# Choosing the first tile's experts inside the prompt's attention, with the kept tensors laid out tile by tile

### Which function is being tuned?

```python
# prompt: mixer A attends to chosen keys, mixer B (latent attention) to all earlier keys
o_p = prompt_mixers(rms_norm(yp, g_norm_mix), ...)      # 512 rows, 8 + 8 heads
x1 = yp + o_p @ w_out
h = rms_norm(x1, g_norm_ffn)
# per tile of 128 rows
q = (xb @ w_peer_q).reshape(128, 8, 2, 64)
s = einsum('thpd,hpnd->thpn', q, peer_sub_keys)         # 2 x 128 keys a head
sv, si = top_k(s, 16)
cand = sv[:, :, 0, :, None] + sv[:, :, 1, None, :]
cv, ci = top_k(cand.reshape(128, 8, 256), 16)
e = si0[ci // 16] * 128 + si1[ci % 16]                  # 128 experts for each row
g = softmax(cv)
act = gelu(einsum('td,thkd->thk', xb, peer_u[e]))
y = x1 + einsum('thk,thkd->td', g * act, peer_v[e])
```

### What does the change do?

The router of the first tile is spread over units 32 to 42 and its choice of experts, both halves, over units 43 to 62 in steps of three or four. To have its input early, the mixing of block 0 is done in units 19 to 26, two matmuls each, and its norm in 28 to 31; the mixing of block 1 moves to 45 to 60. `c0b` is gone from the expert loop. The kept tensors are laid out tile by tile, so that those that are dead by unit 32 give the router its memory. The router's weights come through 3 buffers in place of 6. The ring's first place is now one that attention does not use; the others still wait for the end of the attention, or for `mix_rest`.

```diff
-        TURN_O = {19: 0, 36: 1, 54: 2}
-        MIX = {20: (0, 0, 4), 38: (1, 0, 2)}
-        MIX.update({n: (0, n - 17, n - 16) for n in range(21, 33)})
-        MIX.update({n: (1, n - 37, n - 36) for n in range(39, 53)})
-        MIX_ADD = {33: 0, 53: 1}
-        NORM_0 = (35, 37, 39, 41)
+        TURN_O = {18: 0, 43: 1, 62: 2}
+        MIX = {n: (0, 2 * (n - 19), 2 * (n - 18)) for n in range(19, 27)}
+        MIX.update({n: (1, n - 45, n - 44) for n in range(45, 61)})
+        MIX_ADD = {27: 0, 61: 1}
+        NORM_0 = (28, 29, 30, 31)
+        ROUTE_0 = range(32, 43)
+        CHOOSE_0 = {**{n: 3 for n in range(43, 54)}, **{n: 4 for n in range(54, 62)}, 62: 3}
+        GATE_0 = (54, 62)
...
-        chain_a = [("c0b", 0, 36, MC), ("r1", 38, 54, MR), ...
+        chain_a = [("r1", 38, 54, MR), ...
...
-        w_q0 = [X.view(D), X.view(D), ring[0], ring[1], ring[2], ring[EXTRA + 1]]
+        w_q0 = [Region(OT_AT + 2 * D, OT_AT + 4 * D).view(D), Region(OT_AT + 3 * D, OT_AT + 4 * D).view(D), ring[0]]
...
 @block.gpsimd
-            pool.wait_ge(S["attended"], NU)
-            pool.wait_ge(S["biased"], NU)
-            pool.wait_ge(S["w_used"], KD)
...
-                elif f >= W_OUT_AT:
-                    pool.wait_ge(S["o_up"], 4 + f - W_OUT_AT + 1)
+                elif r < AFTER_AT:
+                    pool.wait_ge(S["w_used"], weights_used("w", 0))
+                elif r == AFTER_AT:
+                    pool.wait_ge(S["attended"], NU)
+                    pool.wait_ge(S["biased"], NU)
+                elif r >= W_OUT_AT:
+                    pool.wait_ge(S["o_up"], 4 + r - W_OUT_AT + 1)
...
 @block.vector
-            choosing = choose_experts(0, 0, PH // 2)
+            def both_halves():
+                for h in range(2):
+                    yield from choose_experts(0, PH // 2 * h, PH // 2 * (h + 1))
+            choosing = both_halves()
...
-                if n >= NU - 2:
-                    for _ in range(8):
-                        next(choosing)
+                for _ in range(CHOOSE_0.get(n, 0)):
+                    next(choosing)
...
-            for _ in range(MC - 16):
-                next(choosing)
...
 first_route on PE
                 for c in range(KD):
-                    pe.wait_ge(S[f"w_q0_in{c // 3}"], 48 if c < 6 else 32)
+                    pe.wait_ge(S[f"w_q0_in{c % 3}"], 16 * (c // 3 + 1))
...
                     last.then_inc(S["w_used"], 1)
-                    if c in (2, 5, 7):
-                        yield
+                    yield
```

### Where does the old version spend its time?

How to read it: one execution, slowest core, us unless ns; L and a number is a source line. 1 busy time by engine, 2 the same in 40 slices (tenths; PEclk the granted TensorE clock), 3 DMA queues, 4 the chain that set the end, 5 groups by cost and what they waited for, 6 DMA issues and landing times.

```text
span 2139.9 us, 26335 instructions
## 1 busy us (share of the span) xinstructions
PE 1697.7 (79%) x8959; PEld 1251.5 (58%) x8959; DVE 1607.2 (75%) x3641; ACT 1006.4 (47%) x1752; POOL 1241.1 (58%) x1251
## 2 busy tenths in 40 slices
PE   8997799865977978997977977957887887764567
PEld 4554565624755756775755765745666665653455
DVE  2464676488898799789796796896989989687541
ACT  2333334304454533565776576753443443243446
POOL 1000000057777777777777676776767777767774
PEclk9998589877987977897989988977997997865668
DMA  6000300169999999999999999997999999999997
GB/s 249 9 8 18 89 1 23 57 267 385 409 408 410 409 389 380 409 374 409 409 409 410 408 408 408 409 376 293 411 394 393 410 412 381 384 409 400 410 409 308
DMA packets 190590, 693.05 MB, mean 324 GB/s; under 512 B 25835, under 2 KB 28278, under 8 KB 187382
## 3 DMA queue, kind: packets, MB, share of 16 engines
q0 software_dynamic: 178608, 674.33, 79.7%
q1 hardware_dynamic: 11846, 17.03, 2.6%
HBM read 687.51 MB, written 3.76 MB: 323 GB/s over the span
## 4 chain that ended last, share of the span: by engine, by line
PE 17%; DVE 17%; DMA 15%; POOL 8%; issue 4%; DVEq 3%; ACT 3%; ACTq 0%
DMA region<-in_peer_v,region 12%; POOL region L668 7%; DVE region L1685 5%; PE ps L2049 4%; PE ps L2242 4%; DVE xall L1696 3%; DVEq L1097 3%; DMA region<-in_peer_u,region 2%; ACT region L1086 1%; PE ps L1999 1%; PE ps L2094 1%; PE ps L2031 1%; PE ps L2066 1%; DVE tables L1685 1%; PE ps L2170 1%
## 5 line engine op out<-in xcount | busy, mean ns | idle before, releaser
L668 POOL DMA_INDIRECT region<-in_peer_u,region x507 | 512.7, 1011 | 603.5 <-DVEq L1097 441.2
L2242 PE MATMUL ps<-ident,region 128*128 128x128 f32 x3312 | 545.3, 321 | 248.5 <-ACT region L1086 216.0
L1685 DVE SCALAR_TENSOR_TENSOR region<-region,h_now 128x1024 f32<-128x1024 f32 x507 | 613.4, 1215 | 162.8 <-DMA region<-in_peer_u,region 152.2
L668 POOL DMA_INDIRECT region<-in_peer_v,region x571 | 577.0, 1011 | 189.0 <-issue 151.7
L1086 ACT ACTIVATE region<-region 128x1024 f32<-128x1024 f32 x414 | 471.8, 1144 | 407.7 <-DMA region<-in_peer_v,region 400.0
L2242 PEld LDWEIGHTS ps<-ident,region 128*128 128x128 f32 x3312 | 458.6, 167 | 343.6 <-ACT region L1086 276.8
L2049 PE MATMUL ps<-w_uk_s,region 128*128 128x512 f32 x544 | 270.6, 622 | 1.3 <-ACT region L946 1.2
L1696 DVE SCALAR_TENSOR_TENSOR xall<-region,xall 128x1024 f32<-128x1024 f32 x157 | 201.8, 1285 | 17.7 <-issue 1.5
L2049 PEld LDWEIGHTS ps<-w_uk_s,region 128*128 128x128 f32 x544 | 97.7, 200 | 73.8 <-issue 70.2
L946 ACT ACTIVATE region<-ps 128x512 f32<-128x512 f32 x136 | 79.8, 587 | 91.3 <-PE ps L2049 86.6
L1685 DVE SCALAR_TENSOR_TENSOR tables<-tables,h_now 128x1024 f32<-128x1024 f32 x69 | 83.9, 1216 | 26.7 <-DMA tables<-in_peer_u,region 24.5
(11 more groups left out here) (413 smaller groups left out, 2782.7 us busy)
## 6 DMA issues: line engine op xcount, KB each, us to landing
region<-in_w_peer_q POOLq DMA_DIRECT2D x31, 512.0 KB, 11.3
region<-in_peer_v,region POOLq DMA_INDIRECT x571, 11.3
region<-in_peer_u,region POOLq DMA_INDIRECT x507, 11.1
region<-in_w_in POOLq DMA_DIRECT2D x8, 882.0 KB, 19.1
region<-in_w_peer_q SPq DMA_DIRECT2D x8, 512.0 KB, 4.4
region<-in_w_out SPq DMA_DIRECT2D x2, 1024.0 KB, 10.9
region<-in_w_out SPq DMA_DIRECT2D x1, 2048.0 KB, 17.0
out_p_y<-xall SPq DMA_DIRECT2D x4, 512.0 KB, 7.1
```

The lines of the kernel that those rows point to most:

```text
L668: pool.indirect_dma_start(ring[r][:], None, table, bass.IndirectOffsetOnAxis(ap=experts[:, t, n:n + 1], axis=0)).then_inc(landed[r], 16)
L1685: v.scalar_tensor_tensor(ring[r][:], ring[r][:], 1.0, h_now[:], ALU.mult, ALU.mult, accum_out=acts[:, t % 2, n:n + 1]).then_inc(S["u_done" ...
L2242: last = te.matmul(ps[6 + c // 4][:, (c % 4) * P:(c % 4 + 1) * P], ring[r][:, c * P:(c + 1) * P], ident[:], is_transpose=True, start=(m == ...
```

### How long did it take before?

| | us |
|---|---|
| three runs | 2134.93, 2139.09, 2147.47 (median 2139.09) |
| profiled execution, its own time | 2141.79 |
| its span in the trace | 2139.9 |
| mask and maximum of unit 32 begins, of unit 43, of unit 48 | 301.96, 336.33, 351.52 |
| mask and maximum of unit 63 begins | 422.39 |
| first operation of the first tile's choice | 414.34 |
| chosen experts of its first half done | 442 |
| first expert gather begins | 442.98 |
| DVE busy, PE busy, DMA queue of the gathers | 75%, 79%, 79.7% |

### What was expected?

Once the gathers run, the DMA engines were taken to bound the kernel. Attention's +13 us, or +8, gave a middle of +10 - 4 - 2, about +4, shaded to nearly no change: 2139 us, range 2125 to 2151.

### Did it help?

Change in run time: +1.4%.

The changed kernel takes 2169.64 us (median of ten runs, 2163.21 to 2181.28) against 2139.17 us: 1.0137 times the time before, 95% interval 1.0111 to 1.0163, about 29 us slower. The profiled execution has a span of 2174.7 us for 2139.9.

The account below looks back on a forecast made before the run.

Parts of the forecast that it names:

- block 3: Attention from unit 48 to its end: bound by DVE at about 4.1 us a unit, 66 us for 78.
- what the end follows: Gather stream: ring places 8 to 15 wait for mix_rest, 33 us behind attention, so the 13.5 us are hardly gained.
- units 19 to 42: Attention: units 19 to 31, two mixing matmuls each at first, +5 us; units 32 to 42, with the router, 43 for 34.
- `mix_rest`: Behind the attention: about 2 us given back from PE kept at its full clock before mix_rest.
- units 43 to 47: Attention units with the first steps of the choice: DVE 5.2 us each, 26 us for 15.
- Given back: The 4.7 us wait for DVE at 493 us goes, worth 3 to 5 us, as the second half no longer delays DVE.
- A step with no evidence: Final sum: about +4 us shaded to nearly no change, as the choice's steps may fit DVE's idle time better than counted.

### Why was the prediction wrong?

The forecast was 2139 us, no change, with a range up to 2151; measured were 2169.64 us. The step that failed is block 3: it was counted as DVE's work, 66 us, with all other engines hidden behind it, and took 85.5.

**Right: what the end follows.** The prediction said that the 13.5 us between the end of attention and the first gather are hardly gained, because the ring's last places wait for `mix_rest`, 33 us behind the end of attention. In the changed kernel the last output came at 468.60 us and the sixteenth place was given at 499.22: 30.6 us. With seven of eight products of one of `mix_rest`'s two tiles left out, that place came 10.3 us earlier and the kernel took 2159.14 us for 2169.64, with attention ending no earlier. With only the first half of the choice inside, the first gather began 16.2 us earlier than before the change, and the kernel was still 1.0052 times as long. In the profiled executions of all the changed kernels, the shift of the span was within 2 us of the shift of that place, but for the one with matmuls added on PE in block 3 whose results nobody reads (30.7 us at the place, 24.2 in the span).

**Right: units 19 to 42.** Five us more were estimated for units 19 to 31, and 43 us for units 32 to 42, from the router's matmuls. They took 6.1 us more and 45.1 us. The router's matmuls are indeed the main part in units 32 to 42: with the choice out of the attention and seven of eight of the router's products left out in all chunks but the first, these units took 36.4 us for 44.5.

**Right in size, for another reason: `mix_rest`.** Two us were expected back because PE would be kept at its full clock before it. The distance from the last output to the sixteenth place fell by 2.7 us (30.6 for 33.3), and the first products of `mix_rest` show why, before the change and after it:

```profile
432.77 2.07 PE L1911 MATMUL ps<-region 128*128 128x512 f32 x2 [1.17 <-ACT region L827]
...
471.21 1.12 PE L1946 MATMUL ps<-region 128*128 128x512 f32 x2 [1.18 <-ACT region L848]
```

Before the change the clock was 0.68 in 430 to 440 us, where `mix_rest` began; in the changed kernel it was 1.00 in 470 to 480. But PE was not kept at its full clock until then: it stood at 0.50 in 428 to 460 us and rose only after that.

**Wrong: block 3.** Estimated were 66 us, from DVE's work at about 4.1 us a unit, for 78 before. It took 85.5 us (383.12 to the last output at 468.60), of which 75.9 in units 48 to 61, for 45.4 with the choice put back where it was. This one term holds 19.5 of the 26 us by which the end of attention (39.3 us later, for an estimate of 13) was missed. The sum counted DVE's work and took it to be the limit. The work was not more than counted: in 383 to 428 us, ten units, DVE was busy for 3.6 us a unit, and a unit took 4.5. What failed is the overlap: a unit is a round trip, DVE's mask, ACT's exponential, PE's transposes and products, and DVE's output, and the steps of the choice stand in DVE's queue between that output and the next unit's mask. The timeline of the changed kernel, two units of block 3:

```profile
419.34 0.87 DVE L1305 MAX8 region<-region 128x8 f32<-128x128 f32 x4
420.13 0.67 DVE L1398 CUSTOM_DVE_ANT_0 region<-ps,region 128x512 f32<-128x512 f32 x1
...
421.07 0.72 ACT L889 ACTIVATE region<-region,stat 128x512 f32<-128x512 f32 x1 [4.21 <-DVE stat L1400]
421.94 0.65 PE L1987 MATMUL ps<-ident,region 128*128 128x128 f32 x4 [1.85 <-ACT region L889]
...
427.55 1.06 PE L1987 MATMUL ps<-ident,region 128*128 128x128 f32 x4
428.54 2.07 PE L1900 MATMUL h_now<-region 64*128 64x512 f32 x2
430.55 1.97 PE L1907 MATMUL h_now<-region 128*128 128x64 f32 x8
432.31 2.02 PE L1930 MATMUL ps<-region 128*128 128x512 f32 x2
432.55 0.28 DVE L1268 TENSOR_SCALAR region<-h_now,stat 128x64 f32<-128x64 f32 x1 [3.50 <-PE h_now L1907]
...
434.12 1.06 PE L1987 MATMUL ps<-ident,region 128*128 128x128 f32 x4
```

At 420 us ACT waits 4.21 us for DVE, because the mask comes behind the choice's maxima, and PE waits 1.85 us for ACT. From 428 us it is turned round: PE, now at half its clock (1.2 of 2.4 GHz), takes 6.57 us a unit (its transposes start at 427.55 and 434.12), and DVE waits 3.50 us for PE. The engines wait for one another in turn, and no busy time shows it: in 383 to 428 us DVE was busy 35.8 of 45 us and PE 35.5.

The Trainium skill, in TensorE: Matmul & The Clock Gate (Architectural detail: the array is 16× 32×32, not 1× 128×128), says that DVE's queue is strictly first in, first out; the mask at 420.13 us that follows the maxima of 419.34 agrees.

**Missed: PE's clock within the attention.** The sum has no term for it. The clock fell to 0.50 in 300 to 320 us (0.75 before) and in 428 to 460 us. With two matmuls whose results nobody reads added to each unit the clock in 428 to 460 us was 0.96 and units 48 to 61 took 65.7 us for 75.9. Without the choice they took 45.4 us, at the full clock. So of the choice's 30.5 us at least 10.2, a third, are the clock's. The added matmuls take PE's time themselves, so how the other 20.3 us part between DVE's queue, the clock and them is not settled. But the queue costs by itself: units 51 to 55, at the full clock, took 23.2 us for 15.6, and the clock fell only after them. In the timed runs the added matmuls gained nothing clear (1.0143 for 1.0137).

The Trainium skill, in TensorE: Matmul & The Clock Gate (What's actually happening), says that PE's clock is halved behind idle time and given back when PE is busy. The first half agrees with the waits of 1.5 to 1.9 us for ACT at 408, 416 and 422 us, ahead of the fall (1.00 in 415 to 420 us, 0.50 from 424 on). The second is not borne out here: in 428 to 460 us PE counts as busy for 30.78 of 32 us at 0.50.

**Wrong cause: units 43 to 47.** Estimated were 26 us, from DVE's steps; they took 31.9. But with the choice put back they still took 29.6 us. It is not DVE: PE waits for ACT around the router's last steps, and its matmuls then take 1.65 us for 0.91, at a clock of 0.57 in 353 to 379 us. How much the waits cost and how much the clock stays open: the matmuls added at these waits did not hold the clock (0.62).

**Given back: not shown.** The wait of 4.7 us for DVE in front of the samples' pages was gone, as forecast. But it was gone as well (0.30 us) with only the first half of the choice inside, where the second half still ran in the expert loop, so the forecast's reason, that this half no longer delays DVE, is not shown. Nor are the 3 to 5 us that it was to return: of the 36.6 us at the sixteenth place 34.8 remained in the span, 1.8 us less, and with the choice put back, where a wait of 3.34 us stayed, the difference was 1.5 us too.

**A step with no evidence.** The sum came to +4 us and was shaded to nothing because the steps might fit DVE's idle time. They do so up to two steps a unit: with the first half of the choice alone inside, at two steps a unit and one from unit 57, units 48 to 61 took 46.5 us for 45.4. Three and four steps were asked for.

**The main cause.** The stream of gathers is fully under way 36.6 us later (the ring's sixteenth place), because attention ends 39 us later, and that has two causes. First, the router and the doubled mixing went into blocks 1 and 2, where PE had no room (busy 20.00 of 20 us in 280 to 300 before): units 25 to 48 take 101.2 us for 66.9, and still 98.3 with the whole choice put back where it was; the router's own matmuls are 10.8 of these 31.4 us. Units 48 to 61 give only 13.1 us back (45.4 for 58.5), and the kernel with the choice put back is 1.0085 times as long as before. Second, the whole choice in units 43 to 62 overfills DVE's queue, and PE's clock falls after the waits: units 48 to 61 take 75.9 us for 45.4 without it, and the kernel is at 1.0137. Its first half costs next to nothing up to unit 62 and lets the attention end 6.9 us earlier than with the choice put back (438.34 for 445.21 us; 1.0052); it is the second half inside the attention that costs, 1.0137 for 1.0052, or 18 us.

Not separated: early mixing, norm, the router's waits, the half clock and the new layout within the other 20.6 us of units 25 to 47. With the router lightened, 6.8 of them lie in units 25 to 31, before the router begins, and 11.8 in units 43 to 47, around its last steps. The layout by itself was not tried.

### What carries over to other kernels?

When work is put into the idle time of an engine that passes each unit on to others, count the room in one unit and not in the sum: here up to two steps a unit were nearly free (1.1 us in 14 units) and three to four cost 30 us in the same 14 units, because they stood in front of what the other engines wait for, and PE's clock fell after the waits. Work moved to an earlier stage where an engine is full can cost more than it gives back where it left: here 31.4 us against 13.1. And before an early start is counted as a gain, look for the last resource that the stream needs: here the ring's sixteenth place, behind `mix_rest`, and not the first gather.

### What did the runs show of the hardware that was not expected?

PE stayed at half its clock for 20 us in which it counts as busy throughout. The window of the kernel with the lighter `mix_rest`:

```profile
440.00:460.00 20.00, 20.00 (x51) 11.07 (x50) 12.95 (x38) 2.59 (x6) 0.00 (x0) 0.50 0.00 0
```

A PE that is slow by its clock looks full: 51 matmul instructions here, against 97 in a full 20 us (400 to 420) at 1.00 with the choice put back. The granted clock, or for the same kind of units the count of instructions beside the busy time, tells the two apart. Matmuls added on PE whose results nobody reads raised the clock in 428 to 460 us, where every unit had two (0.50 to 0.96), but not in 354 to 366 us, in units 43 and 44, which had two each as well (0.50), and hardly at all where they stood only at the router's waits (0.57 to 0.62 in 353 to 379 us).
